# Samples' rows transposed one step later, key products over 128 rows, and a down product in halves, in a hybrid decoder layer

**Profiler page.** The page is one execution under the profiler, slowest core; times in us unless marked ns, Lnnn a source line. Parts: engine busy times, 40 slices in busy tenths (PEclk is TensorE's granted clock), DMA queues, the critical chain, the costliest instruction groups (busy, mean ns, idle before and its releaser), DMA issues.

```text
span 819.1 us, 13957 instructions; the slowest of 8 cores (817.5 to 819.1 us)
## 1 busy us (share of the span) xinstructions
PE 791.7 (97%) x5014; PEld 427.1 (52%) x5014; DVE 368.8 (45%) x587; ACT 240.4 (29%) x452; POOL 194.8 (24%) x239
## 2 busy tenths in 40 slices
PE   3999997999999999999999999999999999999996
PEld 3885544555555555555555555555555544444442
DVE  4787576787787877622222222222222223222222
ACT  3587212445444454421111111111111111111111
POOL 5014025877755546200010100000000000000000
PEclk9999998999999999999999999999999999999998
DMA  8885957275422221146435353422111022333311
GB/s 180 179 244 130 189 81 120 73 162 158 139 105 78 79 102 54 52 111 130 76 66 89 52 102 54 83 47 44 35 27 25 1 81 103 109 123 106 124 54 64
DMA packets 24339, 78.40 MB, mean 96 GB/s; under 512 B 2816, under 2 KB 4608, under 8 KB 23504
## 3 DMA queue, kind: packets, MB, share of 16 engines
q0 software_dynamic: 8400, 27.79, 20.5%
q1 hardware_dynamic: 15648, 49.58, 19.0%
q10 hardware_dynamic: 224, 0.15, 0.1%
HBM read 85.70 MB, written 19.60 MB: 129 GB/s over the span
## 4 chain that ended last, share of the span: by engine, by line
PE 88%; DMA 3%; DVE 3%; issue 2%; POOL 1%; ACT 1%; DVEq 0%; SPq 0%; POOLq 0%; ACTq 0%
PE pb L963 19%; PE pb L967 19%; PE pb L1008 19%; PE pb L721 12%; PE pb L833 6%; PE pb L712 6%; DMA sb_X<-xp 2%; DMA sb_wd<-cwb 1%; PE pb L863 1%; PE pb L704 1%; PE pb L823 1%; PE pb L1016 1%; PE pb L770 1%; DVE sb_ht L1274 1%; DVE sb_ht L1277 1%
## 5 line engine op out<-in xcount | busy, mean ns | idle before, releaser
L1411 DVE TENSOR_TENSOR sb_ht<-pb,sb_sgate 128x422 bf16<-128x422 f32 (+1 forms) x110 | 65.9, 599 | 246.1 <-PE pb L967 246.1
L963 PE MATMUL pb<-sb_xt,sb_gu 128*128 128x422 bf16 (+1 forms) x880 | 175.5, 342 | 0.5 <-DVE sb_wd L1342 0.5
L967 PE MATMUL pb<-sb_xt,sb_gu 128*128 128x422 bf16 (+1 forms) x880 | 175.5, 342 | 0.0
L1008 PE MATMUL pb<-sb_wd,sb_ht 128*128 128x512 bf16 x704 | 152.1, 379 | 0.0
L1140 ACT ACTIVATE sb_sgate<-pb 128x422 f32<-128x422 f32 (+1 forms) x110 | 57.5, 523 | 244.9 <-PE pb L963 244.8
L967 PEld LDWEIGHTS pb<-sb_xt,sb_gu 128*128 128x128 bf16 x880 | 85.4, 97 | 72.2
L963 PEld LDWEIGHTS pb<-sb_xt,sb_gu 128*128 128x128 bf16 x880 | 85.3, 97 | 72.2 <-issue 0.7
L721 PE MATMUL pb<-sb_ht,sb_xt 128*128 128x512 bf16 (+1 forms) x528 | 122.0, 384 | 0.2
L1008 PEld LDWEIGHTS pb<-sb_wd,sb_ht 128*128 128x128 bf16 x704 | 68.9, 98 | 83.0
L712 PE MATMUL pb<-sb_xt,sb_wd 128*128 128x512 bf16 (+3 forms) x672 | 91.5, 296 | 2.2 <-DVE sb_xt L1191 2.2
L721 PEld LDWEIGHTS pb<-sb_ht,sb_xt 128*128 128x128 bf16 (+1 forms) x528 | 50.8, 99 | 56.2 <-issue 3.5
(11 more groups left out here) (123 smaller groups left out, 726.5 us busy)
## 6 DMA issues: line engine op xcount, KB each, us to landing
sb_X<-xp SPq DMA_DIRECT2D x32, 512.0 KB, 4.6
yp<-sb_X SPq DMA_DIRECT2D x32, 512.0 KB, 2.6
sb_gu<-gub POOLq DMA_DIRECT2D x22, 512.0 KB, 6.9
sb_X<-yp SPq DMA_DIRECT2D x16, 512.0 KB, 3.6
sb_wd<-wdb POOLq DMA_DIRECT2D x11, 512.0 KB, 9.1
sb_ht<-wretb POOLq DMA_DIRECT2D x4, 1024.0 KB, 23.4
sb_wd<-cwb POOLq DMA_DIRECT2D x12, 256.0 KB, 9.9
sb_wd<-srT SPq DMA_DIRECT2D x8, 256.0 KB, 3.1
```

What stands on the lines that cost most here:

```text
L963: ins = e.matmul(PB[bg][:, :c1 - c0], lhsT=GU[:, f % 3, kc, 0:128], rhs=XT[:, kc, c0:c1], start=(kc == 0), stop=(kc == 7))
L967: ins = e.matmul(PB[bu][:, :c1 - c0], lhsT=GU[:, f % 3, kc, 128:256], rhs=XT[:, kc, c0:c1], start=(kc == 0), stop=(kc == 7))
L1008: ins = e.matmul(PB[bk][:n, :], lhsT=HT[:, f, mcol(t):mcol(t) + n], rhs=WD[:, f, cb * 512:(cb + 1) * 512], start=(f == 0), stop=(f == NFF ...
L1411: e.tensor_tensor(out=HT[:, f, c0:c1], in0=PB[gu_banks(k)[1]][:, :c1 - c0], in1=sgate[:, k % 2, :c1 - c0], op=ALU.mult).then_inc(S["dve_ht ...
```

**Starting point.**

| what | value |
|---|---|
| median of 3 runs | 821.68 us (821.61 to 822.95) |
| the profiled execution, its own time | 820.82 us |
| its span, slowest core (all cores) | 819.1 us (817.5 to 819.1) |
| TensorE busy | 791.7 us, 97% of the span |
| VectorE, ScalarE, GpSimd busy | 368.8, 240.4, 194.8 us |
| chain that ended last, share of TensorE | 88% |
| TensorE waiting for `normed_rows` (L1323), in all | 3.0 us, once |
| TensorE waiting for `masked_scores` (L1342) ahead of L770, in all | 1.9 us, twice |
| `gn_rsqrt` of the samples (L611), GpSimd | starts at 134.18 us, 1.68 us |
| `key_mask(1)` (L625), GpSimd | starts at 135.85 us, 1.88 us |
| `rope_q(3)`, `rope_k(3)` (L1199, L1201), VectorE | start at 140.00 us, end at 142.46 us |
| `q_sum(3)`, `k_sum(3)` (L519, L526), GpSimd | start at 141.47 us, end at 143.99 us |
| transposes of step 3's queries and keys (L806, L812), TensorE | 146.76 and 146.99 us |
| scores of step 3 (L823), TensorE | starts at 149.15 us |
| samples' down product (L1016), TensorE | starts at 806.18 us, 44 products, 4.94 us |
| add of the last down product (L1460), VectorE | starts at 811.31 us, 0.69 us over 512 columns |
| its square (L1171), ScalarE | starts at 812.14 us, 0.64 us over 513 columns |
| an add of 256 columns (L1307), VectorE; a copy of 256 columns (L1098), ScalarE | 0.41 us; 0.39 us |

**Reference program.**

```python
def _retention_block(S, q, k, v, log_gamma):
    ...
    scores = jnp.einsum('nihd,njhd->nhij', q, k) * decay[None]
    intra = jnp.einsum('nhij,njhe->nihe', scores, v)
    ...
    cross = jnp.einsum('nihd,nhde->nihe', q * q_decay[None, :, :, None], S)
    ...
    S_new = (jnp.exp(L * log_gamma)[None, :, None, None] * S
             + jnp.einsum('njhd,njhe->nhde', k * k_decay[None, :, :, None], v))
    return intra + cross, S_new


def _layer(...):
    ...
    mu = jnp.mean(o, axis=-1, keepdims=True)
    var = jnp.mean(jnp.square(o - mu), axis=-1, keepdims=True)
    o = ((o - mu) * lax.rsqrt(var + GN_EPS)).reshape(N, L, RET_DIM) * ret_norm_g.astype(jnp.float32)
    ret_out = (jax.nn.silu(g.astype(jnp.float32)) * o).astype(x.dtype)

    x = x + jnp.concatenate([conv_out, ret_out], axis=-1) @ w_out
    xn = _rmsnorm(x, norm2_g)
    x = x + (jax.nn.silu(xn @ w_gate) * (xn @ w_up)) @ w_down
```

**Modification.** Four things are moved or rewritten. In the third retention step (`i == 2` on VectorE), `masked_scores(2)` stands ahead of `square_sums(1)` and `normed_rows(1)`. On TensorE, `rows_tr(1)` no longer stands ahead of `values_and_state(2)`, but behind the projection of step 3's values; `queries_keys_tr(3)` follows it and stands ahead of the projection of step 3's gates. The products that update the samples' state read all 128 rows of the masked keys and the values, whose lower 64 rows are set to zero once (a memset on GpSimd in the convolution stage, one on VectorE at its end); for this the buffer `ext` moves. The samples' down product is computed in two halves of 256 columns, each with its own add and square, and the sums of squares are added in TensorE by two products. The list of semaphores, which gains two names, is left out of the diff.

```diff
--- before.py
+++ after.py
...
@@ -273,6 +273,7 @@
     MIXT = R2.bf(8 * MCOLS).rearrange("p (k n) -> p k n", k=8)
     at = 2 * R2.at
     WOUT = R2.bf(8 * D).rearrange("p (k n) -> p k n", k=8)
+    R2.bf(144)
     km = R2.bf(2 * 1024).rearrange("p (r h s e) -> p r h s e", r=2, h=8, s=2)
     kS = R2.bf(512)
     S0B = R2.bf(4 * 512).rearrange("p (c n) -> p c n", c=4)
@@ -280,7 +281,7 @@
     hsb = R2.f32(2 * 512).rearrange("p (r n) -> p r n", r=2)
     cacc = R2.f32(2 * 512).rearrange("p (r n) -> p r n", r=2)
     ubuf = R2.f32(4 * 530).rearrange("p (c n) -> p c n", c=4)
-    ext = R2.f32(4 * 96).rearrange("p (c s t) -> p c s t", c=4, s=16)
+    assert 2 * R2.at <= at + 16 * D + 288
 
 
     R3 = Region("wd", 2 * NFF * D)
@@ -308,6 +309,7 @@
     S32 = R3.f32(256).rearrange("p (h e) -> p h e", h=4)
     Sbf = R3.bf(512).rearrange("p (h e) -> p h e", h=4)
     S0r = R3.f32(2 * 512).rearrange("p (r n) -> p r n", r=2)
+    ext = R3.f32(4 * 96).rearrange("p (c s t) -> p c s t", c=4, s=16)
 
 
     R4 = Region("gu", 3 * 4096)
@@ -569,6 +571,7 @@
                     e.memset(Sbf[:, :, :], 0.0).then_inc(S["pool_head"], 1)
                     e.memset(S32[:, :, :], 0.0).then_inc(S["pool_head"], 1)
                     e.memset(QTm32[:, :], 0.0).then_inc(S["pool_qz"], 1)
+                    e.memset(km[:, :, :, :, :], 0.0).then_inc(S["pool_kz"], 1)
                     e.dma_start(out=S0A[:, :, :], in_=srT[0:4].rearrange("c p n -> p c n")).then_inc(S["d_s0bf"], 16)
                     e.dma_start(out=S0B[:, :, :], in_=srT[4:8].rearrange("c p n -> p c n")).then_inc(S["d_s0bf"], 16)
                 if k == NCONV - 1:
@@ -866,12 +869,13 @@
 
             def sample_products(c):
                 w.wait_ge("pool_km", c + 1)
+                w.wait_ge("pool_kz", 1)
                 w.wait_ge("dve_v", 1)
                 w.wait_ge("act_QK", c + SIDX + 1)
                 for h in range(8):
                     ins = e.matmul(PB[4][:, h * 64:(h + 1) * 64],
-                                   lhsT=km[:64, c % 2, h, :, :].rearrange("p s e -> p (s e)"),
-                                   rhs=vS[:64, h * 64:(h + 1) * 64], start=True, stop=True)
+                                   lhsT=km[:, c % 2, h, :, :].rearrange("p s e -> p (s e)"),
+                                   rhs=vS[:, h * 64:(h + 1) * 64], start=True, stop=True)
                 ins.then_inc(S["pe_skv"], 1)
 
             def values_and_state(i):
@@ -904,8 +908,6 @@
             project(3, 1, 1, "pe_k")
             scores(2)
             sample_products(0)
-            w.wait_ge("act_sg", 2)
-            rows_tr(1)
             values_and_state(2)
 
             for i in range(3, NORD):
@@ -919,9 +921,14 @@
                 w.wait_ge("dve_v", updates(i - 1))
                 w.wait_ge("dve_xt2", i - 4)
                 project(i, 2, 2, "pe_v")
+                if i == 3:
+                    w.wait_ge("act_sg", 2)
+                    rows_tr(1)
+                    queries_keys_tr(3)
                 w.wait_ge("act_mixt", i - 2)
                 project(i, 3, 3, "pe_g")
-                queries_keys_tr(i)
+                if i > 3:
+                    queries_keys_tr(i)
                 w.wait_ge("dve_rq", i)
                 if i - 2 == SIDX:
                     w.wait_ge("dve_rk", updates(i))
@@ -1011,17 +1018,24 @@
 
             (bz, bs) = dn_banks(ZJ)
             w.wait_ge("dve_xd0", ZJ - 3)
-            for f in range(NFF):
-                for cb in range(2):
-                    ins = e.matmul(PB[bz][64 * cb:64 * cb + 64, :], lhsT=HT[:, f, mcol(SAMPLE):mcol(SAMPLE) + 64],
-                                   rhs=WD[:, f, cb * 512:(cb + 1) * 512], start=(f == 0), stop=(f == NFF - 1),
-                                   skip_group_check=True)
-            ins.then_inc(S["pe_dz"], 1)
+            w.wait_ge("dve_xd1", ZJ - 3)
+            for hb, bk in enumerate((bz, bs)):
+                for f in range(NFF):
+                    for cb in range(2):
+                        c0 = 512 * cb + 256 * hb
+                        ins = e.matmul(PB[bk][64 * cb:64 * cb + 64, 0:256],
+                                       lhsT=HT[:, f, mcol(SAMPLE):mcol(SAMPLE) + 64],
+                                       rhs=WD[:, f, c0:c0 + 256], start=(f == 0), stop=(f == NFF - 1),
+                                       skip_group_check=True)
+                ins.then_inc(S["pe_dz"], 1)
             w.wait_ge("d_pairs", 16)
-            w.wait_ge("act_zsq", 1)
-            w.wait_ge("dve_xd1", ZJ - 3)
-            e.matmul(PB[bs][:, 0:1], lhsT=pairs[:, :], rhs=stat[:, SAMPLE, 6:7], start=True, stop=True).then_inc(
-                S["pe_zs"], 1)
+            bp = dn_banks(ZJ - 1)[0]
+            w.wait_ge("dve_xd0", ZJ)
+            for hb in range(2):
+                w.wait_ge("act_zsq", hb + 1)
+                ins = e.matmul(PB[bp][:, 0:1], lhsT=pairs[:, :], rhs=stat[:, SAMPLE, 6 + hb:7 + hb], start=(hb == 0),
+                               stop=(hb == 1))
+            ins.then_inc(S["pe_zs"], 1)
 
 
         def act_prog(e):
@@ -1166,10 +1180,11 @@
                              accum_out=stat[:n, t, 4:5]).then_inc(S["act_ysq"], 1)
 
             w.wait_ge("dve_ze", 1)
-            w.wait_ge("dve_zx", 1)
             w.wait_ge("act_ysq", ZJ)
-            e.activation(out=junk[:, 0:513], in_=XZ[:, 0:513], func=AF.Square,
-                         accum_out=stat[:, SAMPLE, 6:7]).then_inc(S["act_zsq"], 1)
+            for hb in range(2):
+                w.wait_ge("dve_zx", hb + 1)
+                e.activation(out=junk[:, 257 * hb:257 * hb + 256 + hb], in_=XZ[:, 256 * hb:256 * hb + 256 + hb],
+                             func=AF.Square, accum_out=stat[:, SAMPLE, 6 + hb:7 + hb]).then_inc(S["act_zsq"], 1)
             w.wait_ge("dve_zo", 1)
             e.dma_start(out=ys[:, 512:D], in_=XZ[64:128, 0:512]).then_inc(S["o_z1"], 16)
 
@@ -1247,6 +1262,9 @@
                 (bc, cc0) = conv_place(k, 1)
                 if k == NCONV - 1:
                     rope_k(0)
+                    w.wait_ge("pe_v", 1)
+                    e.memset(vS[64:128, :], 0.0).then_inc(S["dve_vz"], 1)
+                    w.wait_ge("dve_vz", 1)
                     decayed_values(0)
                 if k == 0:
                     columns1(3)
@@ -1387,11 +1405,14 @@
                     state_add(i - 1)
                 if i > 2:
                     decayed_values(i)
+                if i == 2:
+                    masked_scores(2)
                 square_sums(i - 1)
                 normed_rows(i - 1)
                 if i >= 3:
                     residual(i - 2, 0)
-                masked_scores(i)
+                if i > 2:
+                    masked_scores(i)
                 if i >= 3:
                     residual(i - 2, 1)
                 if i >= 4:
@@ -1455,17 +1476,19 @@
                 e.scalar_tensor_tensor(out=X[:n, L % 4, 0:D], in0=X[:n, L % 4, 0:D], scalar=stat[:n, t, 5:6],
                                        in1=gf[:n, :], op0=ALU.mult, op1=ALU.mult).then_inc(S["dve_yo"], 1)
             (bz, bs) = dn_banks(ZJ)
-            w.wait_ge("pe_dz", 1)
             w.wait_ge("d_xz", 32)
-            e.tensor_tensor(out=XZ[:, 0:512], in0=XZ[:, 0:512], in1=PB[bz][:, :], op=ALU.add).then_inc(S["dve_zx"], 1)
-            w.wait_ge("dve_zx", 1)
+            for hb, bk in enumerate((bz, bs)):
+                w.wait_ge("pe_dz", hb + 1)
+                xz = XZ[:, 256 * hb:256 * hb + 256]
+                e.tensor_tensor(out=xz, in0=xz, in1=PB[bk][:, 0:256], op=ALU.add).then_inc(S["dve_zx"], 1)
+            w.wait_ge("dve_zx", 2)
             w.wait_ge("d_gz", 32)
             e.scalar_tensor_tensor(out=zg[:, :], in0=XZ[:, 0:512], scalar=32.0, in1=gz[:, :], op0=ALU.mult,
                                    op1=ALU.mult).then_inc(S["dve_zg"], 1)
             w.wait_ge("pe_zs", 1)
-            e.tensor_copy(out=stat[:, SAMPLE, 4:5], in_=PB[bs][:, 0:1]).then_inc(S["dve_zs"], 1)
+            e.tensor_copy(out=stat[:, SAMPLE, 4:5], in_=PB[dn_banks(ZJ - 1)[0]][:, 0:1]).then_inc(S["dve_zs"], 1)
             w.wait_ge("dve_zg", 1)
-            w.wait_ge("act_zsq", 1)
+            w.wait_ge("act_zsq", 2)
             w.wait_ge("pool_rf", ZJ + 1)
             e.tensor_scalar(out=XZ[:, 0:512], in0=zg[:, :], scalar1=stat[:, SAMPLE, 5:6], scalar2=None,
                             op0=ALU.mult).then_inc(S["dve_zo"], 1)
```

More of the change, by code:

```diff
@@ L153 @@
     "act_sq2", "act_xs2", "act_silu", "act_ysq", "act_zsq",
-    "dve_id", "dve_par", "dve_eps", "dve_gf", "dve_xs1", "dve_xt1", "dve_u", "dve_c1", "dve_c2", "dve_mix", "dve_rq", "dve_rk", "dve_v",
+    "dve_id", "dve_par", "dve_eps", "dve_gf", "dve_xs1", "dve_xt1", "dve_u", "dve_c1", "dve_c2", "dve_mix", "dve_rq", "dve_rk", "dve_vz", "dve_v",
     "dve_gs", "dve_c", "dve_gr", "dve_ro", "dve_sa", "dve_pt", "dve_xa0", "dve_xa1", "dve_xt2",
@@ L157 @@
     "pool_head", "pool_r1", "pool_car", "pool_q", "pool_k", "pool_S", "pool_gn", "pool_cg",
```

(2 more changed lines are left out.)

**Outcome.** Run time stayed within half a per cent, up by 0.31%.

| | kernel before | with the change |
|---|---|---|
| median, runs of one comparison | 821.77 us (9 runs) | 824.16 us (9 runs) |
| ratio to before, 95% interval | | 1.0031 (1.002 to 1.0041) |
| profiled execution: its time, its span | 820.82, 819.1 us | 823.83, 822.3 us |
| TensorE busy | 791.7 us (97%) | 791.5 us (96%) |

What follows compares the result with a forecast made beforehand. TensorE, 97% busy and with a chain of waits 88% its own, was taken to set the end. The terms +3.0, -1.0, 0 and -0.3 us sum to +1.7 us, giving 823.4 us, range 821.3 to 825.3.

Steps and rivals of the forecast that it cites:

- The third step: Third retention step: mask first delays the norm, the samples' transposes and step 3's key sum, TensorE waits, clock halves; +3.0 us.
- The memsets: Clearing of the lower 64 rows on GpSimd and VectorE: runs beside work with slack; 0 us.
- The key products over 128 rows: Samples' state update on TensorE: 0.23 instead of 0.33 us per eight products, 0.8 us over 8 pieces, more with entry; -1.0 us.
- The end: Samples' down product: last add and square over 256 columns save 0.28 and 0.25 us, less VectorE's queue; -0.3 us.

**Why the prediction was right, and where it missed.**

The main cause of the measured outcome, 824.16 us against 821.77, is the new order of the third retention step. With that order alone put back, the changed kernel took 820.91 us; with that order alone put into the kernel before, it took 826.04 us against 822.29 us.

The third step. The prediction said that the mask, put ahead of the samples' group norm, holds VectorE, so that the norm, the samples' transposes and step 3's query and key sums come late; that TensorE, whose transposes of these stand ahead of the gate projection, then waits with nothing to do; and that its clock is at half level when it goes on. It put the cost at 3.0 us. On the slowest core the stretch between the scores of steps 2 and 3 grew from 14.34 to 17.56 us, by 3.2 us; on the median core from 14.3 to 16.7 us, by 2.4 us. The mechanism held in each link: the normed rows ended 6.6 us behind the start of step 2's scores where it had been 3.5 us, step 3's key sum 11.1 us behind it where it had been 9.2, TensorE stood idle for 7.1 us of the stretch instead of 4.1, and the gate projection took 3.62 us, at half clock. The half clock itself was no new cost on that core: before, it lay on the value projection (3.62 us) and part of the gate projection (2.45 us), and lasted as long. On two of the eight cores it had been half as long.

What the prediction left open is how the cost divides. Put back alone, the order takes 2.7 us off the stretch from step 2's scores to the samples' down product (672.72 to 670.03 us). With the value projection repeated three times more in the idle stretches, TensorE's clock stayed at its upper level, that stretch was 671.68 us and the kernel took 822.75 us, 1.4 us less than the change with 24 more products. With the gate projection moved into the idle time instead, the stretch was 671.68 us as well, and the kernel took 823.53 us. What was left, 1.65 us, is VectorE's delay: in both kernels TensorE came early to the transposition of step 2's normed rows, behind step 3's scores, and waited 0.2 or 1.4 us for them, as these rows start 15.1 us behind step 2's scores in the new order and 13.2 to 13.4 us in the old one. The other 1.0 us is TensorE's own idle time and the half clock behind it, which either filling removed.

The reason that the normed rows take 2.24 us in the samples' step is that GpSimd's key mask starts 0.2 us ahead of them and runs for 1.89 us. In the other steps a shorter operation of GpSimd, of 0.61 us, starts 0.27 us ahead of the same operation over twice the rows, which then takes 0.89 us; the last one, with GpSimd idle, took 0.68 us. The Trainium skill, SBUF — State Buffer, section SBUF: two separate sides, says that an operation of VectorE with two inputs in SBUF and one of GpSimd that reads SBUF exclude each other for the whole of the one that came first. The trace agrees: the normed rows end 0.55 us behind GpSimd's operation in both cases, before and after the change. So the pair costs about 1.6 us (2.24 less 0.68, an estimate; no run took it apart). In the new order it stands on the path that TensorE waits for, as it did before.

The memsets. The prediction said that they run beside work with slack, and cost 0. This step failed. VectorE's memset of 64 rows by 512 took 0.48 us, with a gap of 0.16 us ahead of it and 0.17 us behind it, and everything up to step 1's query transposes came 0.89 us later on all cores (5.29 to 5.33 us instead of 4.41 or 4.42 behind the meta rows' state products). With the memset moved to GpSimd the stretch was 4.42 us again and the kernel took 823.33 us. The prediction did not ask who waits for VectorE's next results: TensorE had been waiting for step 1's query sum already, by 0.47 us, and an engine whose result is being waited for has no slack at that place. GpSimd's memset of the masked keys, in the convolution stage, cost nothing: from a copy on GpSimd 17 us ahead of it to the meta rows' state products it is 58.5 us before and after, on every core.

The key products over 128 rows. Forecast -1.0 us, measured -1.06 us behind step 3's scores. The amount was right and its make-up was not: the forecast took 0.1 us off each of 8 pieces and added 0.2 us for the entry. The runs show 0.1 us for leaving the 64-row products and 0.1 us for entering them in five pieces, 0.2 us each, and nothing in the pieces that have other 64-row work in front.

The end. Forecast -0.3 us, measured -0.65 us. The mechanism was right and the size off: the last add covers half the columns, so the last square started 5.62 us behind the first of the samples' down products instead of 5.96 us, 0.34 us earlier, and took 0.42 us instead of 0.64; these 0.56 us make most of the 0.65.

The sum was right to 0.8 us, 823.4 forecast and 824.16 measured, and that is luck in part: the memset missed by 0.9 us to one side, the end by 0.35 us to the other, and the third step was put 0.6 us too high for the median core. By stretches of the median core the change costs about 1.6 us; with a retention that starts 0.3 us later in the profiled execution it is 1.9 us. The measured difference is 1.6 to 3.4 us. The later start is not put down to the change: all of it is there 61 us into the program, ahead of the memsets and of everything that moved, and the kernel with the order put back, which was fast, started another 0.4 us later. Its cause stays open.

**What to carry to other kernels.**

Moving an operation ahead on an engine that works in order moves everything behind it back, also by the time that the engine waits for the operation's own input (here 2.86 us, ahead of a mask of 1.29 us). Follow that chain to the next waits of the engine that sets the end, and see which work that engine still has to fill each of them; behind a wait that has been filled the next one can show, as with the gate projection moved forward, where 1.7 of 2.8 us were given back. Ahead of a wait that can't be removed, keep long independent work (here a projection of 1.7 us) between the wait's cause and its use, rather than a short transposition that needs the late result. Ask of any new small operation whose result comes next on its engine and who waits for it: 0.5 us of memset cost 0.9 us of the kernel, though VectorE was busy for only 45% of the span.

**What was not expected of the hardware.**

TensorE's work at half clock in the third step lasts as long before as after (6.8 and 6.9 us on the slowest cores), though the idle time ahead of it differs; what changes is which work falls into it. Repeating a projection three times into the same bank, 24 products that nobody reads, kept the granted clock at 1.00 on all 8 cores through that step, and brought TensorE to the samples' down product 1.0 us sooner than with the idle time left idle. Products over 128 rows, half of them zeros, are faster than the same products over 64 rows between 128-row work: eight of 64 columns take 0.23 us to the start of the next group against 0.33 us, and the group ahead of them 0.45 us against 0.54 us.
